# Twenty projection jobs of the first block as three rounded products each, their bias added by VectorE, and the second query job moved

### What is the reference?

```python
z = h @ w_in + b_in                       # (256 x 1024) @ (1024 x 5912), fp32
(qa, ka, va, qb, kb, vb, qc, kcm, vcm, ksl, vsl, kwn, vwn, g_nsa, g_merge) = jnp.split(z, offs, axis=-1)
o_a = banded_attention(qa, ka, va, ...)   # window 128, 8 heads
o_b = diff_attention(qb, kb, vb, ...)     # 4 heads of two softmaxes
o_c = nsa_attention(qc, compressed kcm/vcm, selected ksl/vsl, window kwn/vwn, gates, ...)
merged = gm[:, :, 0] * (o_a @ w_branch[0]) + gm[:, :, 1] * (o_b @ w_branch[1]) + gm[:, :, 2] * (o_c @ w_branch[2])
x = x + g1 * (merged @ w_out)
x = x + g2 * moe_ffn(h2, ...)             # 32 experts, top 4: 12 MB of fp32 weights each
```

### What was edited?

The jobs from `first_a` to `job_gates` (twelve of the feature kind, two of them called "shifted", and eight token jobs) take the three products. ScalarE makes their w_hi in 18 units of 128 x 1024 or 128 x 1216, VectorE their w_lo in place. VectorE splits the input earlier, in two halves, ahead of the first score step. The bias row is loaded to all partitions and added by VectorE when it empties a token job, so the products with a row of ones go, also for the first two token jobs. The second query job stands behind the first one, ahead of `cmp_hidden_t`, which loses its two fillers.

```diff
         job_hid = job("cmp_hidden", "dve", q_w1)
         query(0)
+        query(1)
         job_hid_t = job("cmp_hidden_t", "act", [])
-        query(1)
+        query(2)
         job("cmp_k", "act", [])
         job_cmp_v = job("cmp_v", "act", [])
-        query(2)
+        job_query3 = query(3)
         job_v_rep = job("cmp_v_rep", "dve", [])
-        job_query3 = query(3)
...
+        for n in range(first_a, job_gates + 1):
+            jb = jobs[n]
+            if jb["kind"] == "token" and jb["tile"] == 1:
+                jb["split"] = jobs[n - 1]["split"]
+                for u in jb["split"]:
+                    w_units[u]["last"] = n
+                continue
+            at = jb["start"] if jb["kind"] == "token" else jb["starts"][0]
+            width = jb["n"] if jb["kind"] == "token" else P
+            jb["split"] = []
+            for rows_k in ((0, 8),) if width < 256 else ((0, 4), (4, 8)):
+                u = len(w_units)
+                place = early_places[u]
+                before = max((v for v in range(u) if w_units[v]["place"] is place), default=None)
+                freed = 0 if before is None else w_units[before]["last"] + 1
+                early_hi_before.setdefault(max(n - 2, freed), []).append(u)
+                units_before.setdefault(max(n - 1, freed), []).append(u)
+                jb["split"].append(u)
...
-                act.dma_start(b_row[0:1, at:at + n], b_in[0:1, c0:c0 + n]).then_inc(bias_in, 16)
+                act.dma_start(b_row[:, at:at + n], b_in[0:1, c0:c0 + n].to_broadcast([P, n])).then_inc(bias_in, 16)
...
             def empty_job(n):
                 jb = jobs[n]
+                for u in early_hi_before.get(n, ()):
+                    unit_loaded(act, u)
+                    place_free(act, u)
+                    act.activation(rounded(unit_hi(u)), unit_source(u), ACT.Copy).then_inc(hT_act, 1)
...
+                if "split" in jb and n <= job_gates:
+                    pe.wait_ge(w_lo_ready, jb["split"][-1] + 1)
+                    if n == first_a:
+                        pe.wait_ge(w_hi_ready, 1)
+                    x_hi, x_lo_ = rounded(x_row_hi), rounded(hT)
+                    parts = [(k, unit_hi(u), unit_source(u), k - w_units[u]["early"][0][0])
+                             for u in jb["split"] for k in range(*w_units[u]["early"][0])]
+                    for rest in ((False, True) if n == first_a else (None,)):
+                        for k, w_h, w_l, at in parts:
+                            if rest and k % 4 == 0:
+                                pe.wait_ge(hT_dve, 5 + k // 4)
+                            products = ((x_hi, w_h), (x_hi, w_l), (x_lo_, w_h))
+                            for x, w in (products if rest is None else products[2:] if rest else products[:2]):
+                                flags = dict(start=(k == 0 and x is x_hi and w is w_h), stop=(k == KD - 1 and x is x_lo_))
+                                if kind == "token":
+                                    ins = pe.matmul(o[:, 0:jb["n"]], x[:, k, P * jb["tile"]:P * jb["tile"] + P],
+                                                    rounded(w[:, at, :]), **flags)
+                                else:
+                                    ins = pe.matmul(o[:, 0:T], rounded(w[:, at, :]), x[:, k, :], **flags)
...
-                    pe.wait_ge(bias_in, 64)
-                    pe.matmul(o[:, 0:m], ones[0:1, :], b_row[0:1, jb["row"]:jb["row"] + m], start=True, stop=False)
                     for k in range(KD):
                         ins = pe.matmul(o[:, 0:m], hT[:, k, P * jb["tile"]:P * jb["tile"] + P], w[:, k, at:at + m],
-                                        start=False, stop=(k == KD - 1))
+                                        start=(k == 0), stop=(k == KD - 1))
...
                 elif kind == "cmp_hidden_t":
-                    keep_busy(o, 2)
                     pe.wait_ge(hid_ready, 1)
...
-                if n == job_gates + 1:
-
-                    dve.wait_ge(job_done, job_gates + 1)
-                    dve.wait_ge(w_hi_ready, 1)
-                    dve.tensor_tensor(rounded(hT), hT, rounded(x_row_hi).bitcast(F32), ALU.subtract).then_inc(hT_dve, 1)
                 for u in units_before.get(n, ()):
                     w_lo(u)
...
                 if kind == "token":
                     m = 128 if jb["gates"] else jb["n"]
-                    ins = dve.tensor_copy(vtok[:, jb["tile"], jb["dest"]:jb["dest"] + m], src[:, 0:m])
+                    dve.wait_ge(bias_in, 64)
+                    row = jb["row"]
+                    ins = dve.tensor_tensor(vtok[:, jb["tile"], jb["dest"]:jb["dest"] + m], src[:, 0:m],
+                                            b_row[:, row:row + m], ALU.add)
...
             for n in range(first_a):
                 empty_job(n)
+            dve.wait_ge(w_hi_ready, 1)
+            for half in range(2):
+                k_ = slice(4 * half, 4 * half + 4)
+                dve.tensor_tensor(rounded(hT[:, k_, :]), hT[:, k_, :], rounded(x_row_hi[:, k_, :]).bitcast(F32),
+                                  ALU.subtract).then_inc(hT_dve, 1)
```

More of the change, by code:

```diff
@@ L735, in split_units @@
             return start
-        first_places = [oT[1].rearrange("p k n -> p (k n)"), cmp_in.rearrange("p a b c -> p (a b c)"),
-                        shifted.rearrange("p k n -> p (k n)")]
+        place_o1, place_o2, place_q = (v.rearrange("p k n -> p (k n)") for v in (oT[1], oT[2], qcT))
+        place_s, place_c = shifted.rearrange("p k n -> p (k n)"), cmp_in.rearrange("p a b c -> p (a b c)")
+        early_places = [place_o1, place_o2, place_q, place_s, place_c] * 2 + [place_o1, place_o2]
+        early_places += [place_q, place_o1, place_o2, place_q, place_o1, arena.view(at_gate + 4096, 1216)]
+        early_hi_before, last_at = {}, {}
+        for n in range(first_a, job_gates + 1):
[16 more added lines that the diff above has]
+                jb["split"].append(u)
+                w_units.append(dict(panel=jb["panels"][0], token=False, early=(rows_k, at, width), first=n, last=n, place=place,
+                                    before=before))
+        n_early = len(w_units)
+        assert n_early == len(early_places)
+        first_places = [place_o1, place_s, place_c]
         for n in range(job_hid, last_gate + 1):
@@ L742, in program @@
                 u = len(w_units)
+                m = u - n_early
                 jb["split"] = [u]
-                units_before.setdefault(max([job_hid if u else job_gates, n - 2] + [m["last"] for m in w_units[-3:-2]]), []).append(u)
-                lo = gateT[:, 16 + 4 * (u % 2):20 + 4 * (u % 2), :].rearrange("p k n -> p (k n)")
+                units_before.setdefault(max([job_hid, n - 2] + [w["last"] for w in w_units[-3:-2]]), []).append(u)
+                lo = gateT[:, 16 + 4 * (m % 2):20 + 4 * (m % 2), :].rearrange("p k n -> p (k n)")
                 w_units.append(dict(panel=jb["panels"][0], starts=jb["starts"], token=False, first=n, last=n,
-                                    place=first_places[u % 3], before=u - 3 if u >= 3 else None,
+                                    place=first_places[m % 3], before=u - 3 if m >= 3 else n_early - 2 if m == 0 else None,
                                     lo=lo if len(jb["starts"]) == 2 else None))
@@ L802, in program @@
         mix_w_hi, mix_w_hi_act, mix_w_lo, y_lo = sem("mixer_out_w_hi"), sem("mixer_out_w_hi_by_act"), sem("mixer_out_w_lo"), sem("mixer_y_lo")
-        x_turned, hT_act, hT_dve = sem("x_turned"), sem("hT_act"), sem("hT_dve")
+        x_turned, hT_act, hT_dve = sem("x_turned"), sem("hT_act_then_early_w_hi"), sem("hT_dve_then_hT_lo")
         slot_in = [sem(f"panel_slot{n}_in") for n in range(4)]
@@ L887, in unit_source @@
             w = w_units[u]
+            if "early" in w:
+                rows_k, at, n = w["early"]
+                return ring[w["panel"] % 4].rearrange("p (k n) -> p k n", k=KD)[:, rows_k[0]:rows_k[1], at:at + n]
             if "starts" in w and len(w["starts"]) == 2:
@@ L898, in unit_hi @@
             w = w_units[u]
+            if "early" in w:
+                return w["place"].rearrange("p (k n) -> p k n", n=w["early"][2])
             if len(w.get("starts", ())) == 2:
@@ L1210, in _ @@
             pool.tensor_copy(rounded(x_row_hi), hT).then_inc(w_hi_ready, 1)
-            for u in range(even_unit0):
-                if u == 1:
+            for u in range(n_early, even_unit0):
+                if u == n_early + 1:
+                    pool.wait_ge(cmp_ready, 1)
+                if u == n_early + 2:
                     pool.wait_ge(job_done, job_hid + 1)
@@ L1863, in run_job @@
                     empty(pe, m)
-                if "split" in jb and kind in ("feature", "gate"):
+                if "split" in jb and n <= job_gates:
[17 more added lines that the diff above has]
+                                    ins = pe.matmul(o[:, 0:T], rounded(w[:, at, :]), x[:, k, :], **flags)
```

(18 more changed lines are left out.)

### What does the profiler show before the change?

One profiled execution on the slowest core, in us unless ns is written; L12 is line 12 of the kernel. 1 busy time (PEld: TensorE's weight loads), 2 busy tenths in 40 slices (PEclk: granted clock), 3 DMA queues, 4 the chain that ended last, 5 costly groups with the idle time before them and its releaser, 6 DMA issues.

```text
span 2037.0 us, 30940 instructions
## 1 busy us (share of the span) xinstructions
PE 1848.4 (91%) x11483; PEld 1129.4 (55%) x11484; DVE 858.5 (42%) x1593; ACT 489.7 (24%) x963; POOL 468.1 (23%) x269
## 2 busy tenths in 40 slices
PE   8999999977999789777877899989999999999997
PEld 5878876422323222212222223378799987879996
DVE  2347543421211111011111122357877776786776
ACT  1323330200000000000000001122545542334553
POOL 0002200134424423433442334232000003510000
PEclk9999999988999889878879899999999999999999
DMA  9454696699999999999999999954256654544662
GB/s 343 143 199 174 248 262 275 275 424 424 425 376 412 427 426 425 425 427 425 424 427 425 425 411 415 413 211 146 83 176 185 185 155 124 170 130 133 184 183 88
DMA packets 189591, 592.14 MB, mean 291 GB/s; under 512 B 10611, under 2 KB 110898, under 8 KB 153556
## 3 DMA queue, kind: packets, MB, share of 16 engines
q1 hardware_dynamic: 187848, 589.53, 75.5%
q10 hardware_dynamic: 1676, 1.66, 0.3%
HBM read 590.10 MB, written 2.63 MB: 291 GB/s over the span
## 4 chain that ended last, share of the span: by engine, by line
PE 69%; DMA 14%; POOL 6%; DVE 6%; issue 3%; ACT 2%; SPq 0%; POOLq 0%; ACTq 0%; DVEq 0%
PE psum L2601 12%; DMA upper<-in_exp_w 11%; PE psum L2330 10%; PE psum L2614 6%; PE psum L2374 5%; POOL upper L1227 5%; PE psum L1875 4%; PE psum L2007 3%; PE psum L2023 3%; PE psum L1886 3%; PE psum L2339 3%; PE psum L2123 2%; PE psum L1972 2%; DMA ring<-in_exp_w 2%; PE psum L2413 2%
## 5 line engine op out<-in xcount | busy, mean ns | idle before, releaser
L3156 DVE TENSOR_SCALAR upper<-psum 128x512 f32<-128x512 f32 (+1 forms) x34 | 23.0, 677 | 626.2 <-PE psum L2339 362.0
L2601 PEld LDWEIGHTS psum<-rounded_upper 128*128 128x128 f32 x2112 | 257.4, 188 | 3.6
L2601 PE MATMUL psum<-rounded_upper 128*128 128x256 f32 x2112 | 258.8, 282 | 0.0
L1221 POOL COPY ring<-upper 128x4096 f32<-128x4096 f32 x30 | 108.2, 3606 | 625.2 <-DMA upper<-in_exp_w 500.3
L2339 PE MATMUL psum<-ring,tables 128*32 128x512 f32 x1152 | 170.9, 734 | 86.6 <-POOL ring L1221 60.8
L1227 POOL COPY upper<-upper 128x2048 f32<-128x2048 f32 x120 | 222.8, 1896 | 61.8 <-PE psum L2374 38.1
L2330 PE MATMUL psum<-ring,tables 128*64 128x512 f32 x896 | 212.9, 632 | 18.6 <-POOL ring L1221 18.4
L1206 POOL CAST rounded_upper<-ring 128x1024 fp32r<-128x1024 f32 x66 | 82.5, 1259 | 454.2 <-PE psum L2601 169.9
L2330 PEld LDWEIGHTS psum<-ring,tables 128*64 128x64 f32 x896 | 65.1, 145 | 167.5 <-issue 137.6
L2339 PEld LDWEIGHTS psum<-ring,tables 128*32 128x32 f32 x1152 | 36.6, 126 | 216.5 <-issue 180.3
L1575 ACT ACTIVATE upper<-upper 128x512 f32<-128x512 f32 x32 | 20.2, 632 | 537.5 <-DVE upper L3156 537.5
(11 more groups left out here) (475 smaller groups left out, 2941.4 us busy)
## 6 DMA issues: line engine op xcount, KB each, us to landing
ring<-in_exp_w SPq DMA_DIRECT2D x97, 2048.0 KB, 20.7
upper<-in_exp_w SPq DMA_DIRECT2D x128, 1024.0 KB, 11.9
upper<-in_exp_w SPq DMA_DIRECT2D x31, 2048.0 KB, 17.6
ring<-in_ffn_w_up SPq DMA_DIRECT2D x88, 512.0 KB, 5.2
ring<-in_mod_w SPq DMA_DIRECT2D x12, 2048.0 KB, 9.9
ring<-in_w_in SPq DMA_DIRECT2D x12, 2048.0 KB, 10.4
ring<-in_ffn_w_down SPq DMA_DIRECT2D x44, 512.0 KB, 5.4
ring<-in_odd_w_in SPq DMA_DIRECT2D x8, 2048.0 KB, 12.3
```

The source lines that it names most:

```text
L1221: pool.tensor_copy(w1_pair[first_pair], w1_ahead).then_inc(w1_in[W1_ORDER[0]], 16)
L2601: ins = pe.matmul(bank[4 + b][:, T * g:T * g + T].rearrange("p (i n) -> p i n", i=NT), w[:, g, k, :], x[:, k], start=(k == m == 0), stop=( ...
```

### How fast was the old version?

| what | value |
|---|---|
| median of 3 runs | 2040.16 us (2033.6 to 2042.59) |
| the profiled execution | 2039.02 us, span 2037.0 us |
| TensorE busy over the span | 1848.4 us (91%) |
| VectorE, ScalarE, GpSimd busy | 858.5, 489.7, 468.1 us |
| chain that ended last | PE 69%, DMA 14%, POOL 6%, DVE 6% |

### What happened to the run time?

New time over old: 1.0041, so close to no change.

The kernel takes 2047.86 us after the change (median of 7 runs, 2043.89 to 2051.67) against 2040.09 us before (7 runs on the same chip): ratio 1.0041, 95% interval 1.0025 to 1.0057. It is slower by 0.4%; the forecast was 2028 us, with 2017 to 2042 as the range. The profiled execution took 2045.54 us, its span is 2043.7 us.

What follows compares the result with a forecast made beforehand. The prediction took TensorE to bound the stage from 59 to 143 us, its savings reaching the end nearly one for one. About 17 us saved, less 4 to 6 us of new waits, gave net 12 us: 2028 us, range 2017 to 2042.

Steps and rivals of the forecast that it cites:

- nearly one for one: What TensorE saves between 59 and 143 us should move the expert weights and the end forward by nearly as much.
- the sum: All TensorE savings forecast for the first block added up, about 17 us before new waits.
- The stage of the twenty jobs: Stretch from 59 to 143 us, claimed to be TensorE's own: busy for all of 84.00 us.
- a job of 256 columns: Twelve feature-type and four wide token jobs: 3.65 us each to become 3.06 us, 9.4 us saved over sixteen.
- The bias products: Four wide ones of 0.62 us and six narrow ones of 0.42 us go, saving 5.0 us.
- The strongest other way: Narrow rounded matmuls cost fp32's cycles per column: four jobs lose about 14 us, kernel about 2043 us; no separate chance given.
- Narrow token jobs: Four jobs of 1.98 or 2.26 us to take 1.8 to 2.0 us if cost goes by columns, saving about 0.9 us.
- The second query in place of the fillers: The fillers at 149.87 us, 1.88 us long, are replaced by the second query job, saving their time.
- New waits in the twenty jobs: TensorE waits for roundings and subtractions queued before softmax steps on ScalarE and VectorE; 4 to 6 us allowed.

### Why was the prediction wrong?

**The main cause.** The change lengthened TensorE's unrolled program by 210 instructions ahead of the expert loop, and so moved the loop's code against the blocks of 256 instructions (packets of 0.02 MB) in which it is fetched. In the two of the 32 experts that have more rows than one pass holds, the branch then had to be fetched when it was taken: TensorE stood still for 4.61 and 4.54 us, ran at a granted clock of 0.51 and 0.50 behind that, and lost 9.0 us each time. The 18 us outweigh the 8.5 us by which the changed kernel reached the loop. Instead of 2028 us, 12 us less than the 2040 us before, it took 2047.86 us. In the profiled execution it is 9.0 us late at the last expert and 6.7 us at the end; where the later blocks gave 2.3 us back wasn't looked into.

With 46 instructions more ahead of the loop, which brings the loop to its old place against the blocks, the changed kernel took 2030.05 us and had neither gap; with the same instructions behind the loop it took 2048.49 us and had both; and the old kernel, made 210 instructions longer ahead of the loop by narrower fillers and repeated waits alone, got both (4.82 and 4.89 us) and took 2063.24 us, while with 256 more it had neither. An instruction packet starts 1.2 to 1.7 us into each of the six gaps of these kernels.

The Trainium skill, "Runtime: NRT & Kernel Launch", section "Instruction fetch mechanics", says that the engine's instruction memory is refilled in blocks of 16 KiB (256 instructions), and that a taken branch whose target isn't in the current window of two pages waits for its fetch. The trace agrees on the block and on the wait: 0.02 MB a packet, about 4.6 us a gap, and 256 instructions more don't bring the gap while 210 do. It doesn't agree on the two pages: in the old kernel a round of the loop with an overfull expert runs 485 TensorE instructions and an ordinary round 64 matmuls and weight loads of a line that the other lacks, 549 together and so more than 512, and nothing was fetched from 620 to 1300 us, while both kinds of round ran. Which blocks are dropped, and so at which places of the loop the gap comes, stays open.

**The step that failed.** The prediction said that what TensorE saves in the first block moves the end forward nearly one for one. With the code's place left aside this holds: the lead of 8.5 us lasted over six experts, and in the changed kernel with the loop's place restored it was 8.3 us at the first expert and 8.0 us at the last, the time 0.37% less than before. The step left out that a longer program moves the code behind it, which cost 2 times 9.0 us. The effect of code placement was no term of the sum and no rival, and the prediction gave a slowdown of over 0.5% a chance of 0.06; that the time ended within 0.5% of before, to which it gave 0.39, is no credit to its mechanism.

**What held.** The stage of the twenty jobs was TensorE's own, as the prediction said, and a job of 256 columns went from 3.65 to 3.07 us, as forecast. The bias products (5.0 us by the forecast) and the fillers went. The strongest other way that the prediction named was about a different thing, and it did not happen: a narrow job (128 or 152 columns) as three rounded products was feared at 0.23 us a matmul, 5.5 us a job, and it took 2.66 us (5.31 us for two).

**What was mis-sized.** The sum was 17 us less 5 us for new waits, net 12; the first block gave 8.5 us. Three terms explain the difference.

- Narrow token jobs: forecast at 1.8 to 2.0 us, a saving of 0.9 us over four; at 2.66 us each they cost 10.6 us instead of the 8.5 us of matmuls before, a loss of 2.1 us, so 3.0 us off. Their time didn't go by columns.
- The second query in place of the fillers: forecast as 1.9 us saved. From the end of the matmuls of the compression layer (the step behind the twenty jobs) to the first of its scores the kernel before took 22.7 us (147.01 to 169.76) and the kernel after 23.2 us (138.02 to 161.24). The wait only moved. The emptying of the compressed keys stood in ScalarE's queue behind exponentials that waited for VectorE, TensorE idled 1.39 us for it, and the next job of 24 matmuls took 4.62 us at a granted clock of 0.63 instead of 3.06 us. The part of this that belongs to the query's place alone wasn't run by itself.
- New waits in the twenty jobs: 3.48 us of idle time between 59 and 143 us, where 4 to 6 us were allowed. One is a wait of 1.14 us for a weight's rest at 110.36, behind a rounding that ScalarE did after its exponentials. This term was about right, 1.5 us less than the 5 us in the sum.

The chain of the kernel after at the wait for the compressed keys:

```profile
150.69 1.09 ACT upper L1363 x4
151.79 0.17 ACT upper L1465
...
152.00 4.62 PE psum L1928 x24
```

### What carries over to other kernels?

A change that adds instructions ahead of a loop with rare branches moves that loop against the fetch blocks. Before the change is judged, look in the loop for idle time put down to "issue" with an instruction packet in the same microseconds, and try the kernel with the code shifted: here the result turned from 0.4% slower to 0.4% faster with 46 instructions. A short standstill of TensorE can cost twice its length where the lower clock follows and the buffers of a transfer-bound stream fill up meanwhile: the six gaps of 4.4 to 4.9 us made their experts 7.1 to 10.5 us longer. Price narrow matmuls by a row of that width, not by columns.

### What did the runs show of the hardware that was not expected?

- At one place the loop fetches no code for 680 us (620 to 1300 us), at another two packets. Each of the six gaps seen (two each in the changed kernel, in that kernel with 46 instructions behind the loop, and in the old one with 210 ahead of it) held TensorE for 4.4 to 4.9 us, though the packet is only 0.02 MB and takes 1.0 to 1.1 us. A fetch that came when the branch was already running (555.43 us in the old kernel) cost nothing.
- A matmul with its weight load stopped getting shorter with its width. 48 rounded ones took 5.31 us at 128 columns and 5.32 us at 152 (111 ns each), against 3.07 us for 24 at 256 columns (128 ns). The fillers in fp32 took 4.95 us for 42 records of 120 columns (118 ns), 6.92 us for 60 of 80 (115 ns) and, in the old kernel with 256 more instructions, 6.47 us for 56 of 68 (116 ns), against 4.58 us for 20 of 256 (229 ns):

```profile
15.41 4.95 PE L1831 MATMUL psum<-tables 128*128 128x120 f32 x42
```

(timeline of the changed kernel with 46 instructions more ahead of the loop), and in the old kernel with 210 more:

```profile
20.20 6.92 PE L1793 MATMUL psum<-tables 128*128 128x80 f32 x60
```

That is also why padding by narrower fillers isn't free: the first panel's job began 8.1 us later in the old kernel with 210 more instructions, and 9.4 us later with 256 more.
